# Delta rule: the products for T and for its transpose signalled apart, VectorE's other steps between masks and updates, B kept in PSUM

## The chip, the cores and the metric

The kernel runs on one core of a Trainium2 chip. The metric is the device time of one launch in microseconds (us), as the median of the runs. Below, PE is TensorE, DVE is VectorE, ACT is ScalarE, POOL is GpSimd, and SP is the queue that issues most DMAs.

## The reference, cut to what matters

The kernel computes one encoder layer: projections, a gated delta rule (4 heads of 128) and stick-breaking attention side by side, an output projection, and a mixture of experts, for 2048 prompt tokens and 32 sample tokens. The change lies in the delta rule alone. There the reference solves a unit lower triangular system for every block of tokens:

```python
lower = jnp.where(strict, jnp.einsum('bhnid,bhnjd->bhnij', kbeta, kc) * decay, 0.0)
rhs = jnp.concatenate([vc * bc[..., None], kbeta * jnp.exp(gc)[..., None]], axis=-1)
sol = lax.linalg.triangular_solve(lower, rhs, left_side=True, lower=True, unit_diagonal=True)
u, w = sol[..., :dv], sol[..., dv:]
attn = jnp.where(incl, jnp.einsum('bhnid,bhnjd->bhnij', qc, kc) * decay, 0.0)
```

Block by block, with the state s, v_new = u - w s, o = q s + attn v_new, and s becomes s a + k^T v_new (q and k with their decays). The output o is normalised per head (RMSNorm with a gain) and multiplied by a gate z.

## The kernel before, in words

The stage is the function `delta` (L835). Its turn 0 handles the 32 sample tokens, and its turns 1 to 16 each handle one tile of 128 prompt tokens (a block of the kernel is 128 tokens, not 64). Each engine has its own program, and each runs strictly in the order written there; the engines meet by counters that a `Line` names step by step (`then_inc`, and `done(...)` for the wait). One turn does the following.

- **Solving.** With L the lower matrix of one head, T = (1 + L)^-1 is built in levels. DVE makes LT, the transpose of L (`b_lower`, L1244); PE transposes it back into the PSUM bank P2[0] (L1105); DVE masks that to B (L1250, written to SBUF) and forms T = ident - B (L1252). POOL makes the transposed start from LT with two operations of its own: BT (L1403) and TT = ident - BT (L1405).
- **A level** (six of them, l = 1 to 6; `level` of PE at L1110 and of DVE at L1261) works on the four heads in two halves of two heads. PE multiplies L by T into P1[half] (L1117, "LT"); DVE masks that to M (L1266, "m"); PE multiplies T by M and the transpose of M by TT, alternating by head, into P2[half] (L1126, L1127, one signal "TLT" for a half); DVE subtracts both from T and TT (L1272, L1273, one signal "T" for a half). Level 6 needs TT alone.
- **Between levels.** PE, after levels 2, 3 and 4, does work of the next turn: the eight transposes of `a_rows` (L1043), `a_sums` (L1052 to L1062) and `a_decay` (L1070). DVE, after level l and ahead of the masks of level l + 1, does: after 1 `c_norm` (L1296) and `a_decays` (L1219), after 2 `c_gain` (L1301), after 3 `a_norms` (L1224 to L1229), after 4 `c_gate` (L1309), after 5 `a_rows` (kn L1237, qn L1238).
- **Using T.** u (L1142) and wT (L1146) from TT, then wS, qS, aV and kV with the state S; woven into them are the transposes of the next turn (L1076), and after them its products kk and kq (L1097, L1101). On DVE: vn (L1278), LT of the next turn, the row sums of o squared (L1283), B and T of the next turn, then `c_state` (S += ..., L1289, and a small scaling, L1291) and `b_weights` (AT, L1257).
- **POOL's queue** in a turn: gm and r (L1367, L1371), dm, kb, qd, vb, kbe, the decay of S (L1415), kd, the small e_all (L1398), BT, TT, and last the reciprocal root for the output norm (L1420), which waits for the scaling of `c_state`.
- **SP's queue** in a turn: the load of the next tile, then, after the gate step, z, keys, values and a fill of an unrelated DRAM buffer with zeros. After turn 0 the state goes out by a DMA, and DVE clears S when that has landed.

Each matrix product of two 128x128 fp32 tiles is two PE instructions in the trace.

The order of PE in a level before:

```python
for h in (2 * half, 2 * half + 1):
    if l < LEVELS - 1:
        nc.tensor.matmul(P2[half][0:n, 0, h % 2, 0:n], TT[...], M[...], start=True, stop=True)
    mm = nc.tensor.matmul(P2[half][0:n, 1, h % 2, 0:n], M[...], TT[...], start=True, stop=True)
mm.then_inc(pe_b.sem, pe_b.did(f"TLT{l}{half}"))
```

Of the kernel before, what the change touches and what calls it, by code (L numbers as in the profile page):

```python
# [24 lines left out]
P = 128  # L25
# [809 lines left out]
def delta(nc, g):  # L835
# [21 lines left out]
                + [f"{a}{l}{h}" for l in range(1, LEVELS) for a in ("LT", "TLT") for h in range(2)])  # L857
    act_b = Line(g.sem("steps_act_b"), ["knT", "kbT", "qnT", "qdT"])
    dve_b = Line(g.sem("steps_dve_b"), ["LT", "B0", "T0", "AT"] + [f"{a}{l}{h}" for l in range(1, LEVELS) for a in ("m", "T") for h in range(2)])
# [8 lines left out]
    with ExitStack() as life:  # L868
# [20 lines left out]
        LT, AT, T, TT, B, BT = (g.sb("d_" + n, [P, H, P], at=life) for n in ("LT", "AT", "T", "TT", "B", "BT"))  # L889
# [39 lines left out]
        with nc.Block() as block:  # L929
# [106 lines left out]
            def _(pe):  # L1036
# [71 lines left out]
                def level(turn, l):  # L1108
                    later, n, tile, at = shape(turn)
                    for half in range(2):  # L1110
                        if l == 1:
                            done(pe, dve_b, turn, "T0")
                            done(pe, pool_b, turn, "T0T")
                        else:
                            done(pe, dve_b, turn, f"T{l - 1}{half}")
                        for h in (2 * half, 2 * half + 1):
                            mm = nc.tensor.matmul(P1[half][0:n, h, 0:n], LT[0:n, h, 0:n], T[0:n, h, 0:n], start=True, stop=True)  # L1117
                        mm.then_inc(pe_b.sem, pe_b.did(f"LT{l}{half}"))
                    for half in range(2):
                        done(pe, dve_b, turn, f"m{l}{half}")  # L1120
                        if l == 1 and half == 1:

                            done(pe, act_b, turn, "qdT")
                        for h in (2 * half, 2 * half + 1):
                            if l < LEVELS - 1:
                                nc.tensor.matmul(P2[half][0:n, 0, h % 2, 0:n], TT[0:n, h, 0:n], M[0:n, h, 0:n], start=True, stop=True)  # L1126
                            mm = nc.tensor.matmul(P2[half][0:n, 1, h % 2, 0:n], M[0:n, h, 0:n], TT[0:n, h, 0:n], start=True, stop=True)  # L1127
                        mm.then_inc(pe_b.sem, pe_b.did(f"TLT{l}{half}"))

                def body(turn, follows):  # L1130
# [5 lines left out]
                    done(pe, dve_b, turn, f"T{LEVELS - 1}1")  # L1136
# [54 lines left out]
            def _(dve):  # L1191
# [39 lines left out]
                def a_rows(turn):  # L1231
# [5 lines left out]
                    V.tensor_tensor(kn[0:n], X[1][0:n], heads(r[0:n, H:2 * H], n), ALU.mult).then_inc(dve_a.sem, dve_a.did("kn"))  # L1237
                    V.tensor_tensor(qn[0:n], X[0][0:n], heads(r[0:n, 0:H], n), ALU.mult).then_inc(dve_a.sem, dve_a.did("qn"))  # L1238
# [7 lines left out]
                def b_begin(turn):  # L1246
                    later, n, tile, at = shape(turn)
                    done(dve, pe_b, turn, "L")
                    L_rows = P2[0][:].rearrange("p a b n -> p (a b) n")
                    V.tensor_tensor(B[0:n, :, 0:n], L_rows[0:n, :, 0:n], g.level[0:n, 0:1, 0:n].to_broadcast([n, H, n]), ALU.mult).then_inc(dve_b.sem, dve_b.did("B0"))  # L1250
                    done(dve, dve_b, turn, "B0")
                    V.tensor_tensor(T[0:n, :, 0:n], g.ident[0:n, 0:n].unsqueeze(1).to_broadcast([n, H, n]), B[0:n, :, 0:n], ALU.subtract).then_inc(dve_b.sem, dve_b.did("T0"))  # L1252
# [6 lines left out]
                def level(turn, l):  # L1259
                    later, n, tile, at = shape(turn)  # L1260
                    for half in range(2):  # L1261
                        hh = slice(2 * half, 2 * half + 2)
                        done(dve, pe_b, turn, f"LT{l}{half}")
                        if l == 1:
                            done(dve, pool_b, turn, "T0T")
                        V.tensor_tensor(M[0:n, hh, 0:n], P1[half][0:n, hh, 0:n], g.level[0:n, l:l + 1, 0:n].to_broadcast([n, 2, n]),  # L1266
                                        ALU.mult).then_inc(dve_b.sem, dve_b.did(f"m{l}{half}"))
                    for half in range(2):
                        hh = slice(2 * half, 2 * half + 2)
                        done(dve, pe_b, turn, f"TLT{l}{half}")  # L1270
                        if l < LEVELS - 1:
                            V.tensor_tensor(T[0:n, hh, 0:n], T[0:n, hh, 0:n], P2[half][0:n, 0, :, 0:n], ALU.subtract)  # L1272
                        V.tensor_tensor(TT[0:n, hh, 0:n], TT[0:n, hh, 0:n], P2[half][0:n, 1, :, 0:n], ALU.subtract).then_inc(dve_b.sem, dve_b.did(f"T{l}{half}"))  # L1273
# [11 lines left out]
                def c_state(turn):  # L1285
                    later, n, tile, at = shape(turn)
                    done(dve, pe_c, turn, "kV")
                    done(dve, pool_c, turn, "S_dec")
                    V.tensor_tensor(S[:], S[:], X[3][:], ALU.add).then_inc(dve_c.sem, dve_c.did("state"))  # L1289
                    done(dve, dve_c, turn, "o_sum")  # L1290
                    V.tensor_scalar(osn[0:n], oss[0:n], 1.0 / DD, EPS, ALU.mult, ALU.add).then_inc(dve_c.sem, dve_c.did("o_eps"))  # L1291

# [18 lines left out]
                def body(turn, follows):  # L1311
                    later, n, tile, at = shape(turn)
                    for l in range(1, LEVELS):
                        level(turn, l)

                        if later and l in (1, 2, 4):
                            {1: c_norm, 2: c_gain, 4: c_gate}[l](turn - 1)

                        if follows and l in (1, 3, 5):
                            {1: a_decays, 3: a_norms, 5: a_rows}[l](turn + 1)  # L1320
# [9 lines left out]
                    if not later:  # L1330

                        dve.wait_ge(s_sout, 16)
                        V.memset(S[:], 0.0).then_inc(s_fresh, 1)

                def start(turn):
                    a_decays(turn)
                    a_norms(turn)
                    a_rows(turn)
                    b_lower(turn)
                    b_begin(turn)  # L1340
                    b_weights(turn)

                def end():
                    c_norm(g.TILES)
                    c_gain(g.TILES)
                    c_gate(g.TILES)
# [1294 lines left out]
```

## Time and profile before

| what | value |
|---|---|
| median of 3 runs | 3790.07 us (3787.09 to 3793.56) |
| the profiled execution, its own time | 3794.25 us |
| span of the profiled execution | 3791.9 us |
| PE busy over the span | 3230.5 us (85%) |
| DVE, ACT, POOL busy | 1341.3, 936.7, 801.2 us |
| mean granted clock of PE | 0.935 of full speed |
| the delta stage | from about 988 to 1640 us of the span |

The profile is of one execution; the span is the stretch between its first and last instruction. Busy times are unions of instruction times on an engine. A row of the timeline merges neighbouring instructions of one line and gives start, duration, engine, line, what is written and read, their count, and in brackets how long the engine sat idle before and what ended that. The granted clock is 1.00 at 2.4 GHz and 0.50 at 1.2 GHz.

### The profile page before, as it was taken

Reading aid. Unit: us, or ns where it says so; the run is one execution under the profiler, and the core shown is the slowest. Engines: PE = TensorE matmul, PEld = TensorE weight load, DVE = VectorE, ACT = ScalarE, POOL = GpSimd, SP = SyncE. Lnnn points to the kernel's source line nnn. Section 1 sums busy time; section 2 is a strip of 40 time slices with the busy share of each in tenths; the row PEclk is TensorE's granted clock in tenths of the full one; section 3 lists DMA queues with packets and bytes.
Section 4 is the critical chain, followed back from the end, with each engine's and each line's share of the span. In section 5 each row is a group of like instructions: output and inputs, shape, how many; then the busy total and the mean of one; then the engine's idle time right before and its main releaser. Section 6 shows DMA issues by size and latency. Waiting matters only on the chain. (4 is left out here: it accounts for less than half of the span.)

```text
span 3791.9 us, 59791 instructions
## 1 busy us (share of the span) xinstructions
PE 3230.5 (85%) x22007; PEld 2128.2 (56%) x22008; DVE 1341.3 (35%) x2564; ACT 936.7 (25%) x1995; POOL 801.2 (21%) x826
## 2 busy tenths in 40 slices
PE   7999999899688888867777777999599999899960
PEld 3454544687477777744544443555366666566640
DVE  2203021130365656546666664323411111011126
ACT  1111111110111111136666664232011111011111
POOL 0000000000233333336555553000000000000014
PEclk9999999999699999979899998999699999999985
DMA  8121221111122222210000020333568758946358
GB/s 309 61 86 64 76 78 59 48 42 49 32 95 84 90 90 85 86 57 23 15 12 12 7 91 22 118 114 113 222 248 309 274 215 300 396 161 249 111 174 299
DMA packets 240665, 471.51 MB, mean 124 GB/s; under 512 B 20298, under 2 KB 79378, under 8 KB 240546
## 3 DMA queue, kind: packets, MB, share of 16 engines
q1 hardware_dynamic: 185224, 345.67, 25.8%
q10 hardware_dynamic: 43548, 85.72, 6.2%
q0 software_dynamic: 11776, 38.58, 3.0%
q8 instruction: 71, 1.16, 0.1%
q14 instruction: 46, 0.38, 0.0%
HBM read 354.76 MB, written 115.15 MB: 124 GB/s over the span
## 5 line engine op out<-in xcount | busy, mean ns | idle before, releaser
L601 PE MATMUL p_pm<-hT,w_in 128*128 128x512 f32 (+1 forms) x1600 | 570.0, 518 | 9.7 <-issue 8.1
L601 PEld LDWEIGHTS p_pm<-hT,w_in 128*128 128x128 f32 x1600 | 305.6, 192 | 268.7 <-issue 241.1
L1765 POOL TENSOR_TENSOR a_A<-a_prod,a_A 128x512 f32<-128x512 f32 (+4 forms) x328 | 334.8, 1023 | 303.9 <-DVE a_prod L1708 297.6
L2423 DVE TENSOR_TENSOR e_h_<-e_sg,e_pu 128x128 f32<-128x128 f32 x162 | 46.7, 288 | 802.2 <-PE e_pu L2313 802.2
L1577 PE MATMUL a_z<-keysT,a_qin 64*128 64x512 f32 (+4 forms) x656 | 176.5, 612 | 170.1 <-DVE a_prod L1708 163.2
L2313 PE MATMUL e_pg<-e_wg,e_xT 128*64 128x256 f32 x2592 | 300.5, 385 | 19.0 <-DMA e_wu<-in_w_up 17.9
L2313 PE MATMUL e_pu<-e_wu,e_xT 128*64 128x128 f32 x5184 | 296.7, 273 | 0.0
L2325 PE MATMUL e_py<-e_wd,e_hT 128*64 128x512 f32 x1296 | 296.0, 598 | 0.0
L2313 PEld LDWEIGHTS e_pu<-e_wu,e_xT 128*64 128x64 f32 x5184 | 288.6, 137 | 11.7
L2313 PEld LDWEIGHTS e_pg<-e_wg,e_xT 128*64 128x64 f32 x2592 | 188.8, 139 | 152.5 <-issue 71.2
L2298 POOL DMA_INDIRECT e_x_<-h_d,e_idx_ x82 | 77.5, 946 | 907.1 <-DVE e_idx_ L2414 860.3
L1889 PE MATMUL x_po_<-w_out,x_mT 128*128 128x512 f32 (+1 forms) x544 | 244.1, 603 | 7.7 <-ACT x_mT L1932 7.7
L1708 DVE TENSOR_TENSOR_SCAN a_prod<-a_z,a_prod,a_fresh 128x512 f32<-128x512 f32 (+3 forms) x192 | 207.1, 1080 | 114.7 <-ACT a_z L1635 114.2
L611 PE MATMUL p_pm<-w_in,hT 128*128 128x260 f32 (+3 forms) x816 | 241.0, 455 | 0.0
L1586 PEld LDWEIGHTS a_tr<-ident,a_A 128*128 128x128 f32 (+1 forms) x1104 | 133.1, 155 | 116.7 <-issue 106.0
L611 PEld LDWEIGHTS p_pm<-w_in,hT 128*128 128x128 f32 (+1 forms) x816 | 151.4, 187 | 82.9 <-issue 64.5
L1708 DVE TENSOR_TENSOR_SCAN a_prod<-a_z,a_fresh 128x512 f32<-128x512 f32 (+4 forms) x136 | 148.6, 1095 | 111.3 <-ACT a_z L1635 111.0
L1649 ACT COPY a_AT<-a_tr 128x512 f32<-128x512 f32 (+4 forms) x246 | 127.0, 516 | 225.4 <-PE a_tr L1586 225.3
L1586 PE MATMUL a_tr<-ident,a_A 128*128 128x128 f32 (+1 forms) x1104 | 178.1, 306 | 2.8 <-POOL a_A L1765 2.8
L1117 PE MATMUL d_p<-d_T,d_LT 128*128 128x128 f32 (+1 forms) x816 | 131.9, 303 | 52.0 <-DVE d_T L1252 37.1
L1642 ACT ACTIVATE a_A<-a_z 128x512 f32<-128x512 f32 (+4 forms) x328 | 175.5, 535 | 1.1 <-PE a_z L1577 1.1
L1889 PEld LDWEIGHTS x_po_<-w_out,x_mT 128*128 128x128 f32 (+1 forms) x544 | 98.7, 186 | 130.8 <-issue 120.0
(328 smaller groups left out, 4217.6 us busy)
## 6 DMA issues: line engine op xcount, KB each, us to landing
e_wg<-in_w_gate SPq DMA_DIRECT2D x32, 2048.0 KB, 9.6
e_wu<-in_w_up SPq DMA_DIRECT2D x32, 2048.0 KB, 15.1
e_wd<-in_w_down SPq DMA_DIRECT2D x32, 2048.0 KB, 17.5
y_d<-d_zero SPq DMA_DIRECT2D x16, 1536.0 KB
y_d<-e_y_ ACTq DMA_DIRECT2D x162, 128.0 KB, 4.9
w_later<-in_w_ada SPq DMA_DIRECT2D x16, 1024.0 KB, 5.5
w_in<-in_w_in SPq DMA_DIRECT2D x6, 2048.0 KB, 20.0
conv_d<-conv_out ACTq DMA_DIRECT2D x48, 256.0 KB, 2.0
```

The lines of the kernel that those rows point to most:

```text
L601: mm = nc.tensor.matmul(out[:, 0:n], w[:, k, col:col + P], hT[:, k, a:a + n], start=(k == 0), stop=(k == KT - 1))
L611: mm = nc.tensor.matmul(out[0:n, 0:size], hT[:, k, t * P:t * P + n], w[:, k, col:col + size], start=(k == 0), stop=(k == KT - 1))
L1117: mm = nc.tensor.matmul(P1[half][0:n, h, 0:n], LT[0:n, h, 0:n], T[0:n, h, 0:n], start=True, stop=True)
L1577: nc.tensor.matmul(Z[i % 2][e][0:n, 0:W], q_in[turn % 2][half, j, 0:n], KT[half, j, first * P:first * P + W], start=True, stop=True, tile_ ...
L1586: tr = nc.tensor.transpose(TR[e][:, k, 0:n], A[i % 3][e][0:n, k * P:(k + 1) * P], g.ident[0:n, 0:n])
L1642: nc.scalar.activation(beta[i % 3][e][0:n, 0:W], Z[i % 2][e][0:n, 0:W], ACT.Sigmoid, scale=SCALE).then_inc(s_beta[e], 1)
L1649: nc.scalar.copy(AT[i % 2][e][:].rearrange("p (k n) -> p k n", n=P)[:, 0:blocks, 0:n], TR[e][:, 0:blocks, 0:n]).then_inc(s_ev[e], 1)
L1708: V3.tensor_tensor_scan(backward(prod[0:n, head, left:right]), backward(keep[i % 2][e][0:n, 0:W]), backward(fresh[0:n, 0:W] if gi else fre ...
L1765: G_.tensor_tensor(A[i % 3][e][0:n, 0:W], prod[0:n, head, left + 1:right + 1], beta[i % 3][e][0:n, 0:W], ALU.mult).then_inc(s_a[e], 1)
L1889: mm = nc.tensor.matmul(p_o[0:n, c * 512:(c + 1) * 512], mT[:, k, 0:n], w[:, k, c * 512:(c + 1) * 512], start=(k == 0), stop=(k == KT - 1))
L2313: mm = nc.tensor.matmul(out[c * RB:(c + 1) * RB, 0:n], lhs, w[:, c * HF + col:c * HF + col + n], start=start, stop=stop, tile_position=(0, ...
L2325: mm = nc.tensor.matmul(p_y[c * RB:(c + 1) * RB, :], hT[:, f % HFT, f // HFT, :], wd[:, buf, f, c * HD:(c + 1) * HD], start=(f == 0), stop ...
```

## The change: what it does, and the diff

PE's level writes the first products to P2[half], slot 0. The products for T ("MT") go to P2[half], slot 1, for both halves, each half with a signal of its own; after them the products for TT ("MTT") go to P1[half], again a signal for each half. The next level's first products wait for T alone, and the products MT wait for TT of the level before as well as for the mask. The first level's first products wait for T of the start (DVE) and no longer for TT of the start (POOL); MT of level 1 waits for that.

DVE's level does both masks, then the steps handed to it as `between`, then T of both halves, then TT of both halves. `c_state` of the turn before and `b_weights` of this turn move into level 1, `a_decays` and `c_norm` into level 2, `c_gain` and `c_gate` into level 3, `a_norms` into level 4, kn into level 5, qn into level 6. The clearing of S moves into `c_state`. The SBUF tile B is gone: the mask writes in place in PSUM, and T = ident - B reads it there.

```diff
                 def level(turn, l):        # PE
                     for half in range(2):
-                        if l == 1:
-                            done(pe, dve_b, turn, "T0")
-                            done(pe, pool_b, turn, "T0T")
-                        else:
-                            done(pe, dve_b, turn, f"T{l - 1}{half}")
+                        done(pe, dve_b, turn, "T0" if l == 1 else f"T{l - 1}{half}")
                         for h in (2 * half, 2 * half + 1):
-                            mm = nc.tensor.matmul(P1[half][0:n, h, 0:n], LT[...], T[...], start=True, stop=True)
+                            mm = nc.tensor.matmul(P2[half][0:n, 0, h % 2, 0:n], LT[...], T[...], start=True, stop=True)
                         mm.then_inc(pe_b.sem, pe_b.did(f"LT{l}{half}"))
                     for half in range(2):
                         done(pe, dve_b, turn, f"m{l}{half}")
+                        if l > 1:
+                            done(pe, dve_b, turn, f"TT{l - 1}{half}")
+                        elif half == 0:
+                            done(pe, pool_b, turn, "T0T")
+                        if l < LEVELS - 1:
+                            for h in (2 * half, 2 * half + 1):
+                                mm = nc.tensor.matmul(P2[half][0:n, 1, h % 2, 0:n], TT[...], M[...], start=True, stop=True)
+                            mm.then_inc(pe_b.sem, pe_b.did(f"MT{l}{half}"))
+                    for half in range(2):
                         for h in (2 * half, 2 * half + 1):
-                            if l < LEVELS - 1:
-                                nc.tensor.matmul(P2[half][0:n, 0, h % 2, 0:n], TT[...], M[...], start=True, stop=True)
-                            mm = nc.tensor.matmul(P2[half][0:n, 1, h % 2, 0:n], M[...], TT[...], start=True, stop=True)
-                        mm.then_inc(pe_b.sem, pe_b.did(f"TLT{l}{half}"))
+                            mm = nc.tensor.matmul(P1[half][0:n, h, 0:n], M[...], TT[...], start=True, stop=True)
+                        mm.then_inc(pe_b.sem, pe_b.did(f"MTT{l}{half}"))
...
                 def b_begin(turn):        # DVE
-                    V.tensor_tensor(B[0:n, :, 0:n], L_rows[...], g.level[...], ALU.mult)
+                    V.tensor_tensor(L_rows[...], L_rows[...], g.level[...], ALU.mult)
-                    V.tensor_tensor(T[0:n, :, 0:n], g.ident[...], B[...], ALU.subtract)
+                    V.tensor_tensor(T[0:n, :, 0:n], g.ident[...], L_rows[...], ALU.subtract)
...
-                def level(turn, l):
+                def level(turn, l, between):
+                    halves = [(half, slice(2 * half, 2 * half + 2)) for half in range(2)]
+                    for half, hh in halves:
                         done(dve, pe_b, turn, f"LT{l}{half}")
-                        V.tensor_tensor(M[0:n, hh, 0:n], P1[half][0:n, hh, 0:n], g.level[...], ALU.mult)
+                        V.tensor_tensor(M[0:n, hh, 0:n], P2[half][0:n, 0, :, 0:n], g.level[...], ALU.mult)
+                    for step in between:
+                        step()
+                    if l < LEVELS - 1:
+                        for half, hh in halves:
+                            done(dve, pe_b, turn, f"MT{l}{half}")
+                            V.tensor_tensor(T[0:n, hh, 0:n], T[0:n, hh, 0:n], P2[half][0:n, 1, :, 0:n], ALU.subtract)
+                    if l == 1:
+                        done(dve, pool_b, turn, "T0T")
+                    for half, hh in halves:
+                        done(dve, pe_b, turn, f"MTT{l}{half}")
+                        V.tensor_tensor(TT[0:n, hh, 0:n], TT[0:n, hh, 0:n], P1[half][0:n, hh, 0:n], ALU.subtract)
...
+                    level(turn, 1, step(True, b_weights, now) + step(later, c_state, before))
+                    level(turn, 2, step(follows, a_decays, after) + step(later, c_norm, before))
+                    level(turn, 3, step(later, c_gain, before) + step(later, c_gate, before))
+                    level(turn, 4, step(follows, a_norms, after))
+                    level(turn, 5, step(follows, a_keys, after))
+                    level(turn, 6, step(follows, a_queries, after))
                     c_values(turn)
                     if follows:
                         b_lower(turn + 1)
                     c_sums(turn)
                     if follows:
                         b_begin(turn + 1)
-                    c_state(turn)
-                    if follows:
-                        b_weights(turn + 1)
```

## Rows read from the trace of the kernel before

**Rows 1.** Busy time by stretch; the delta stage (columns: the page's engines, PEclk, DMA).

```profile
988.00:1640.00 652.00, 547.68 (x4181) 502.29 (x4178) 382.50 (x873) 98.00 (x207) 232.90 (x221) 0.92 0.25 84
```

**Rows 2.** PE's waits, 1298.9 to 1633 us: total us, times, longest.

```profile
PE d_p L1117 <- DVE d_T L1252: 23.8, 9, 2.7
```

**Rows 3.** Timeline of one turn, from B to the first product of level 1.

```profile
1336.83 1.26 POOL L1403 TENSOR_TENSOR d_BT<-d_LT,level 128x512 f32<-128x512 f32 x1 [0.51 <-DVE d_LT L1244]
...
1337.50 0.69 DVE L1250 TENSOR_TENSOR d_B<-d_p,level 128x512 f32<-128x512 f32 x1 [0.16 <-PE d_p L1105]
1338.17 1.26 POOL L1405 TENSOR_TENSOR d_TT<-ident,d_BT 128x512 f32<-128x512 f32 x1
1338.22 1.75 DVE L1252 TENSOR_TENSOR d_T<-ident,d_B 128x512 f32<-128x512 f32 x1
...
1340.11 2.07 PE L1117 MATMUL d_p<-d_T,d_LT 128*128 128x128 f32 x8 [2.65 <-DVE d_T L1252]
```

**Rows 4.** Timeline, turn 1: T's start and TT's start.

```profile
1033.47 0.69 DVE L1252 TENSOR_TENSOR d_T<-ident,d_B 128x512 f32<-128x512 f32 x1
1033.55 1.74 POOL L1405 TENSOR_TENSOR d_TT<-ident,d_BT 128x512 f32<-128x512 f32 x1
```

**Rows 5.** Timeline: the later transposes, then level 3 of the same turn.

```profile
1348.37 1.04 PE L1043 MATMUL d_x<-ident,d_ct 128*128 128x128 f32 x8
...
1349.24 1.06 PE L1117 MATMUL d_p<-d_T,d_LT 128*128 128x128 f32 x8
...
1349.89 0.87 DVE L1266 TENSOR_TENSOR d_m<-d_p,level 128x256 f32<-128x256 f32 x2
...
1350.37 0.49 PE L1126 MATMUL d_p<-d_m,d_TT 128*128 128x128 f32 x2
...
1351.56 0.42 DVE L1272 TENSOR_TENSOR d_T<-d_T,d_p 128x256 f32<-128x256 f32 x1 [0.80 <-PE d_p L1127]
...
1351.90 0.42 DVE L1273 TENSOR_TENSOR d_TT<-d_TT,d_p 128x256 f32<-128x256 f32 x1
```

**Rows 6.** Timeline: first product of level 6, and u, in the same turn.

```profile
1361.01 0.71 PE L1117 MATMUL d_p<-d_T,d_LT 128*128 128x128 f32 x4
...
1365.27 1.15 PE L1142 MATMUL d_x<-d_vb,d_TT 128*128 128x128 f32 x8 [0.68 <-DVE d_TT L1273]
```

**Rows 7.** Busy time by stretch, with PEclk: after T's wait, the rest, turn 0.

```profile
1340.00:1343.40 3.40, 3.29 (x15) 3.24 (x16) 2.10 (x5) 0.00 (x0) 1.01 (x1) 0.51 0.00 0
1343.40:1365.00 21.60, 18.89 (x149) 17.09 (x148) 16.40 (x41) 2.49 (x6) 5.99 (x5) 1.00 0.25 83
1001.50:1019.00 17.50, 15.85 (x163) 13.76 (x164) 8.84 (x40) 2.51 (x6) 5.54 (x5) 0.50 0.18 46
```

**Rows 8.** DVE by shape, 1298.9 to 1633 us: busy us, mean ns, idle before.

```profile
L1301 DVE TENSOR_TENSOR d_og<-d_o,d_gain 128x512 f32<-128x512 f32 x9 | 6.2, 684 | 0.0
L1224 DVE TENSOR_REDUCE d_ss<-d_sq 128x8 f32<-128x1024 f32 x8 | 9.7, 1212 | 0.0
```

**Rows 9.** ACT by shape, 1640 to 2340 us: a_z lies in PSUM, a_A in SBUF.

```profile
L1642 ACT ACTIVATE a_A<-a_z 128x512 f32<-128x512 f32 x224 | 135.2, 604 | 0.0
L1635 ACT ACTIVATE a_z<-a_z 128x512 f32<-128x512 f32 x224 | 130.4, 582 | 7.1
```

**Rows 10.** POOL by shape, 1298.9 to 1633 us.

```profile
L1371 POOL TENSOR_TENSOR d_r<-d_ssn,minus_half 128x8 f32<-128x8 f32 x8 | 13.1, 1637 | 60.5 <-DVE d_ssn L1229 60.5
L1420 POOL TENSOR_TENSOR d_orr<-d_osn,minus_half 128x4 f32<-128x4 f32 x9 | 9.1, 1009 | 11.7 <-DVE d_osn L1291 11.7
```

**Rows 11.** PE's timeline in the attention stage: two gaps.

```profile
1703.72 1.13 PE L1577 MATMUL a_z<-keysT,a_qin 64*128 64x512 f32 x4 [1.52 <-DVE a_prod L1708]
1799.79 0.92 PE L1577 MATMUL a_z<-keysT,a_qin 64*128 64x384 f32 x4 [1.78 <-DVE a_prod L1708]
```

**Rows 12.** Busy time by stretch behind those two gaps, with PEclk.

```profile
1703.70:1707.10 3.40, 2.74 (x22) 1.59 (x22) 2.49 (x3) 3.21 (x7) 2.13 (x2) 1.00 0.02 5
1800.70:1804.10 3.40, 3.40 (x25) 3.06 (x24) 2.93 (x5) 1.83 (x4) 1.93 (x3) 0.50 0.00 0
```

More of the change, by code:

```diff
@@ L856, in delta @@
     pe_b = Line(g.sem("steps_pe_b"), ["knT", "kbT", "qnT", "qdT", "kk", "kq", "L"]
-                + [f"{a}{l}{h}" for l in range(1, LEVELS) for a in ("LT", "TLT") for h in range(2)])
+                + [f"{a}{l}{h}" for l in range(1, LEVELS) for a in (("LT", "MT", "MTT") if l < LEVELS - 1 else ("LT", "MTT")) for h in range(2)])
     act_b = Line(g.sem("steps_act_b"), ["knT", "kbT", "qnT", "qdT"])
-    dve_b = Line(g.sem("steps_dve_b"), ["LT", "B0", "T0", "AT"] + [f"{a}{l}{h}" for l in range(1, LEVELS) for a in ("m", "T") for h in range(2)])
+    dve_b = Line(g.sem("steps_dve_b"), ["LT", "B0", "T0", "m10", "m11", "AT", "T10", "T11", "TT10", "TT11"]
+                 + [f"{a}{l}{h}" for l in range(2, LEVELS) for a in (("m", "T", "TT") if l < LEVELS - 1 else ("m", "TT")) for h in range(2)])
     pool_b = Line(g.sem("steps_pool_b"), ["D", "kb", "qd", "vb", "kbe", "kd", "e_all", "B0T", "T0T"])
@@ L1110, in level @@
                     for half in range(2):
-                        if l == 1:
-                            done(pe, dve_b, turn, "T0")
-                            done(pe, pool_b, turn, "T0T")
-                        else:
-                            done(pe, dve_b, turn, f"T{l - 1}{half}")
+                        done(pe, dve_b, turn, "T0" if l == 1 else f"T{l - 1}{half}")
+                        if l == 1 and half == 1:
+                            done(pe, act_b, turn, "qdT")
                         for h in (2 * half, 2 * half + 1):
-                            mm = nc.tensor.matmul(P1[half][0:n, h, 0:n], LT[0:n, h, 0:n], T[0:n, h, 0:n], start=True, stop=True)
+                            mm = nc.tensor.matmul(P2[half][0:n, 0, h % 2, 0:n], LT[0:n, h, 0:n], T[0:n, h, 0:n], start=True, stop=True)
                         mm.then_inc(pe_b.sem, pe_b.did(f"LT{l}{half}"))
@@ L1237, in a_rows, with a_queries @@
                     V.tensor_tensor(kn[0:n], X[1][0:n], heads(r[0:n, H:2 * H], n), ALU.mult).then_inc(dve_a.sem, dve_a.did("kn"))
+                def a_queries(turn):
+                    later, n, tile, at = shape(turn)
                     V.tensor_tensor(qn[0:n], X[0][0:n], heads(r[0:n, 0:H], n), ALU.mult).then_inc(dve_a.sem, dve_a.did("qn"))
@@ L1291, in c_state @@
                     V.tensor_scalar(osn[0:n], oss[0:n], 1.0 / DD, EPS, ALU.mult, ALU.add).then_inc(dve_c.sem, dve_c.did("o_eps"))
+                    if not later:
+                        dve.wait_ge(s_sout, 16)
+                        V.memset(S[:], 0.0).then_inc(s_fresh, 1)
                 def c_norm(turn):
@@ L1312, in body, with step @@
                     later, n, tile, at = shape(turn)
[L1313 to L1320, printed above, removed]
+                    before, now, after = turn - 1, turn, turn + 1
+                    def step(when, what, which):
+                        return [lambda: what(which)] if when else []
+                    level(turn, 1, step(True, b_weights, now) + step(later, c_state, before))
[4 more added lines that the diff above has]
+                    level(turn, 6, step(follows, a_queries, after))
                     c_values(turn)
@@ L1337, in start @@
                     a_norms(turn)
-                    a_rows(turn)
+                    a_keys(turn)
+                    a_queries(turn)
                     b_lower(turn)
                     b_begin(turn)
-                    b_weights(turn)
                 def end():
+                    c_state(g.TILES)
                     c_norm(g.TILES)
```

33 lines of the change are left out of this document (10 added, 23 removed).

## The prediction

> **What bounds the kernel now.** I read the busy time by stretch first. The delta stage is 652 us of the span, and PE works in 548 of them, at a mean granted clock of 0.92 [rows 1]. No engine is full there, so the stage is a chain, and the question is what PE waits for. The view of PE's waits names one large item: before the first product of a turn's level 1, PE waits for T, 9 times in 9 turns, 23.8 us in all, 2.65 us each [rows 2].
>
> The timeline shows why [rows 3]. T = ident - B takes 1.75 us on DVE, though the mask before it, a product of the same shape, takes 0.69 us. It starts 0.05 us behind POOL's TT and ends 0.54 us after that. In turn 1 the order was the other way round: T started 0.08 us ahead of POOL, took 0.69 us, and POOL's operation took 1.74 us instead of 1.26 [rows 4]. Both read two SBUF operands, and whichever starts second waits. The mask ran from 1337.50 to 1338.19 beside POOL's BT (1336.83 to 1338.09) and kept its 0.69 us: one of its operands is in PSUM [rows 3].
>
> Next I read one level, and then the whole solving part [rows 5, 6]. From the first product of level 1, at 1340.11 [rows 3], to u, at 1365.27, pass 25.16 us. Behind the long wait the clock is 0.51 for 3.40 us, then 1.00 up to u, although PE waits there too, 0.68 us ahead of u [rows 6, 7].
>
> **The change part by part.** The profiled execution took 3794.25 us, 2.35 more than its span and 4.2 (0.11%) above the median of the runs, 3790.07. The saving is summed against it and then taken off the median.
>
> *B in PSUM, T from it.* T no longer has two SBUF operands. Its cost lies between 0.68 us (the same shape from SBUF with POOL quiet, [rows 8]) and today's 1.75. I take 0.69, since the mask is the nearest row: it too had one PSUM operand and ran beside POOL. The mask now writes to PSUM, which no DVE row shows. The nearest pair is on ACT: the same shape takes 0.582 us into PSUM and 0.604 into SBUF [rows 9]. I take no difference, with bounds of -0.02 and +0.1 us a turn, under 2 us in all. T is ready 1.75 - 0.69 = 1.06 us sooner. POOL's TT still ends at 1339.43 [rows 3]; PE's first products no longer wait for it, and MT of level 1, which does, comes only 1.13 us after them, at about 1340.1. So the whole 1.06 us counts.
>
> The row says that a PSUM operand costs DVE 0.692 against 0.684 us, 8 ns [rows 3, 8]. The Trainium skill ("VectorE: DVE Perf Modes", the section on the TRN2 errata) gives a fixed part of 58 cycles from SBUF and 120 from PSUM, which speaks against leaving B there: 62 cycles at its 0.96 GHz are some 65 ns, an estimate, and the saving would be 1 us smaller over 16 turns. The sum goes by the row.
>
> *A level.* From the rows of level 3: eight PE instructions (four heads) take 0.87 us, so 0.11 each; the first mask starts 0.65 us after the first product; the masks take 0.87 us; PE's next products start 1.13 us after the first [rows 5]. They then run for 16 x 0.11 + 0.10 (a first product after a wait is slower; an estimate: T could start 1.19 us after them, 0.88 of it for eight instructions, leaving 0.1 and 0.2 for the results to arrive). Before, PE then waited for T and TT of a half, which DVE made one after the other. Now MT of both halves comes first, so T is made while MTT runs, and the next products follow MTT at once: a level is 1.13 + 1.86 = 3.0 us. DVE's operations follow each other at 0.34 us for 0.42 us of duration [rows 5], so neighbours overlap by 0.08.
>
> *What DVE does between, and what hides it.* The masks end at 1.52. T of half 0 (0.42, and 0.06 to PE) has to start by 2.5 if nothing else of PE lies between the levels, and by 3.4 if an insert of some 0.9 does. That leaves 1.0 or 1.9 us for `between`. By level:
> - 1: AT and S, 0.68 each as a product of this shape, and one of four columns, below 0.2 by its size (an estimate): T starts at 2.7, and the level takes 3.2, 0.2 over. TT of both halves then delays the masks of level 2 by 0.2.
> - 2: two steps, 0.8; PE has the eight transposes (0.87). Hidden. 3.0 + 0.2 + 0.9 = 4.1.
> - 3: gain and gate, 1.4; PE has ten instructions of `a_sums`, 1.1. Hidden. 4.1.
> - 4: the sum of squares, 1.21 [rows 8], and two small ones; PE has eight instructions. Hidden. 3.9.
> - 5: kn, 0.68. Hidden without an insert. 3.0.
> - 6: TT alone, so eight products: they are there at 1.13 + 0.10 + 0.88 + 0.2 = 2.3; qn ends at 2.1 in their shadow, TT of both halves at 2.8, u at 2.9.
>
> Together 21.2 us, against 25.16 now: 4.0 saved. Before, the same DVE steps stood ahead of the masks, most of them in PE's way; kn and qn before level 6 show it: that level takes 4.26 us [rows 6].
>
> *Waits that the order brings.* The output norm of level 2 now follows one level behind `c_state`; in between POOL makes the root, 1.01 us [rows 10]. By the schedule above the scaling ends 2.8 us into level 1 and POOL about 1.2 later, at 4.0; the norm's turn comes at 3.2 + 0.9 + 0.9 = 5.0, 1 us to spare. Behind it on DVE stand T and TT of level 2, and on POOL, behind the root, the mask gm, wanted only in level 4. kn needs the other root, 1.64 us [rows 10]: it is asked for 2.9 us into level 4 (3.9 long), ready at about 4.8, and wanted at 3.9 + 1.5: 0.6 to spare. T in level 5 has 0.4 more. A late root costs its excess alone. On SP's queue the loads behind the gate step leave one level sooner, and the next tile's load right after, each most of a turn ahead of its reader. On ACT the store of the gated output moves with it. From u to the next B nothing changes.
>
> *The sum.* 4.0 + 1.06, some 5.0 us a turn. Fifteen turns: 75. Turn 1 had no long T, and its first level now holds the clearing of S behind a DMA: 2.5, between 0 and 5. Turn 0 (32 rows, at clock 0.50 throughout [rows 7]): 2, between 0 and 5. That is 80 with PE at full clock.
>
> *The clock.* Today each turn pays for a low stretch behind the 2.65 us gap [rows 7]. The gap becomes about 1.5 us. In the attention stage a gap of 1.52 us was followed by a clock of 1.00, one of 1.78 by 0.50 [rows 11, 12]. So 1.5 is near the edge. In a low stretch MT and MTT of level 1 take 1.7 us longer, of which DVE's steps hide 0.3: 1.4 a turn. I take 4 of 16 turns, 6 us; the bounds are 0 and 22. The saving is 74 us: **3716 us** from the median.
>
> **The rivals.**
> 1. *The low stretch stays in every turn.* For it: the gap is close to 1.78, and the start of level 1 has a second, short gap before MT. Against it: 1.52 stayed at 1.00. The saving is 80 - 22 = 58: 3732 us.
> 2. *T does not do what the change says of it*: with one operand in PSUM it still waits for POOL, up to 1.75 us. Then the 1.06 goes, the gap stays at 2.6 and with it the low stretch, so 4.0 - 1.4 = 2.6 a turn, some 40 us: 3750. Against it: the mask's 0.69 beside POOL.
> 3. *A root or another step comes late* by 1 us more than I drew, in both places: T waits in levels 2 and 5, and about 0.5 us a turn is lost, 8 us: 3724. Inside the range.
> 4. *Slower: PE falls to the low clock and does not leave it.* The place is levels 1 to 3; turn 0 shows 17.5 us at 0.50 although PE is busy for 15.85 of them [rows 7]. Three stretches of 3.40 us, at 1.4 to 1.7 each, eat the 5.0 saved; from the fourth on a turn is slower than now. At 0.50 all through, a turn's 246 PE instructions (by the code 136 in the levels, 84 from u to L, 26 of the next turn between levels) last 27 us more; with some 7 of it hidden in waits a turn is 15 us over today's, and 15 turns give 4015 us. Against it: after the wait PE was busy for 3.29 of 3.40 us and rose, and the new levels have shorter gaps than the old.
>
> **How the numbers follow.** The forecast has 0.60, rival 1 0.20, rival 2 0.10, rival 3 0.06, and the slower one 0.04. The low end, 3700, is the full 80 (3710) and 10 more, if turns 0 and 1 gain all of a turn and DVE overlaps more. The high end, 3745, takes in rivals 1 and 3 together (3740) and the PSUM bounds; beyond it lie rivals 2 and 4, 0.14. Of a time about 0.2% (7.6 us) can be told from no change. Every case but the fourth is faster by far more: faster 0.94; the same 0.02 and slower 0.04, from the fourth and from what I did not see.
>
> **What would show it.** T of the start at about 0.69 us beside POOL's TT, and PE's gap before level 1 at 1.5; T's start 0.3 us after the first MT of a level ends on PE, with MTT running, and the next level's first product with no wait but in level 1; levels 5 and 6 at 3.0 and 2.9 us; a turn of about 33 us from vn to vn; PEclk of the stage at 0.97 or more. It is wrong if T keeps 1.75 us, if DVE shows waits for POOL's roots, or if each turn has stretches at 0.50.

## The result, and the profile after

| | before | after |
|---|---|---|
| median of the runs, us | 3791.61 (3787.09 to 3793.56) | 3724.19 (3721.71 to 3729.89) |
| profiled execution, us | 3794.25 | 3721.99 |
| span, us | 3791.9 | 3719.6 |
| delta stage, us | 658.0 | 596.9 |

The median before is now of four runs, one more than in the table ahead of the prediction. The ratio is 0.9826, with a 95% interval of 0.9809 to 0.9843: 67 us saved. The forecast was 3716, 8 us less, and the measurement lies in its range. The stage is counted from PE's first transposes of d_ct to the first transposes of the attention's keys. The two rows that mark it in the changed kernel, from PE's timeline:

```profile
982.27 1.46 PE L1044 MATMUL d_x<-ident,d_ct 128*32 128x128 f32 x6 [22.00 <-DMA d_ct<-conv_d]
...
1579.18 1.11 PE L1572 MATMUL a_tr<-ident,a_og 128*128 128x128 f32 x4 [9.69 <-DMA a_og<-in_cache_k]
```

So the stage gave 61.1 us. The other 6 of the pair lie in stages whose code is the same: the projection ahead of it took 987.4 us before and 982.3 after, the attention behind it (to the routing) 1018.7 and 1012.6. In a second trace of the changed kernel (e10, below) these were 985.3 and 1016.3, and over all traces of this document the attention took from some 1005 us (e9) to some 1020 (e5). They vary by themselves; by the stage, of which the kernel before has one trace, the change is worth 61 to 62 us.

Busy time by stretch (columns as in [rows 1]). First the whole stage in the kernel before: it ends at 1645.42, so the "1640" of the table ahead and the window of [rows 1] are some 5 us short. Then, of the changed kernel, the stage, 3.4 us behind the start of level 1 in two turns, and three turns between them and after.

```profile
987.41:1645.42 658.01, 548.27 (x4182) 502.71 (x4182) 383.59 (x876) 98.59 (x207) 233.89 (x223) 0.92 0.25 85
982.30:1579.20 596.90, 520.30 (x4183) 483.38 (x4183) 371.04 (x876) 98.56 (x207) 233.25 (x223) 0.95 0.29 93
1270.50:1273.90 3.40, 3.40 (x18) 3.40 (x18) 2.54 (x8) 0.00 (x0) 1.01 (x1) 0.50 0.00 0
1304.60:1308.00 3.40, 3.25 (x28) 2.96 (x27) 3.32 (x9) 0.00 (x0) 1.01 (x1) 1.00 0.00 0
1273.90:1372.90 99.00, 88.24 (x725) 82.48 (x724) 63.89 (x148) 17.25 (x36) 40.47 (x38) 1.00 0.32 103
```

PE has the same work as before, in 61 us less (4182 instructions; the wider window of the second row takes in one more). The clock behind the start of level 1, which [rows 7] show for one turn of before, was at its lower level (0.50, 1.2 GHz) in 14 of the turns 2 to 16 there. Now it is in 5 of them, and in the other 10 it stays at 1.00 (2.4 GHz).

PE's waits from 1261.5 to 1566 us (us in total, times, longest), to be held against [rows 2]:

```profile
PE d_p L1117 <- DVE d_T L1259: 13.6, 9, 1.5
PE d_x L1146 <- DVE d_TT L1283: 6.0, 9, 0.7
PE d_p L1131 <- DVE d_m L1271: 5.5, 9, 0.7
```

The wait for T fell from 2.65 us a turn to 1.51. Inside the levels, apart from small waits, one is left that the prediction did not have: the third row, 0.6 us a turn, in front of L1131, the products for TT. The timeline of one turn shows both, the start and the last level:

```profile
1303.11 1.27 POOL L1416 TENSOR_TENSOR d_TT<-ident,d_BT 128x512 f32<-128x512 f32 x1
1303.17 0.69 DVE L1259 TENSOR_TENSOR d_T<-ident,d_p 128x512 f32<-128x512 f32 x1
1303.91 1.16 PE L1117 MATMUL d_p<-d_T,d_LT 128*128 128x128 f32 x8 [1.51 <-DVE d_T L1259]
...
1306.21 1.06 PE L1131 MATMUL d_p<-d_TT,d_m 128*128 128x128 f32 x8
1306.71 0.74 DVE L1278 TENSOR_TENSOR d_T<-d_T,d_p 128x256 f32<-128x256 f32 x2
1307.17 1.16 PE L1117 MATMUL d_p<-d_T,d_LT 128*128 128x128 f32 x8
...
1311.34 1.06 PE L1117 MATMUL d_p<-d_T,d_LT 128*128 128x128 f32 x8
...
1315.45 1.14 PE L1117 MATMUL d_p<-d_T,d_LT 128*128 128x128 f32 x8
...
1319.51 1.06 PE L1117 MATMUL d_p<-d_T,d_LT 128*128 128x128 f32 x8
...
1322.59 1.06 PE L1117 MATMUL d_p<-d_T,d_LT 128*128 128x128 f32 x8
1323.24 0.87 DVE L1271 TENSOR_TENSOR d_m<-d_p,level 128x256 f32<-128x256 f32 x2
...
1324.24 1.15 PE L1131 MATMUL d_p<-d_TT,d_m 128*128 128x128 f32 x8 [0.59 <-DVE d_m L1271]
...
1326.08 1.15 PE L1146 MATMUL d_x<-d_vb,d_TT 128*128 128x128 f32 x8 [0.68 <-DVE d_TT L1283]
```

T takes 0.69 us beside POOL's TT, where [rows 3] had 1.75. The rows of L1117 are the levels' first products, and none but the first waits in this turn: T's updates (L1278) end while the products for TT (L1131) run. From 1303.91 to u at 1326.08 pass 22.17 us, where [rows 3, 6] had 25.16.

### The profile page after: what moved, and what is told of

Read it like the earlier page. It is cut to its first block and busy times, and to the rows that moved or that the text cites. A ratio compares the mean times of both kernels' runs of the same rounds, so it can differ in the third digit from the quotient of the medians.

```text
span 3719.6 us, 60067 instructions
## 1 busy us (share of the span) xinstructions
PE 3191.0 (86%) x22007; PEld 2103.2 (57%) x22008; DVE 1328.5 (36%) x2564; ACT 936.8 (25%) x1995; POOL 802.0 (22%) x826
## 5 line engine op out<-in xcount | busy, mean ns | idle before, releaser
L1588 PEld LDWEIGHTS a_z<-keysT,a_qin 64*128 64x128 f32 (+1 forms) x656 | 55.9, 194 | 206.7 <-issue 198.0
## 6 DMA issues: line engine op xcount, KB each, us to landing
e_wd<-in_w_down SPq DMA_DIRECT2D x32, 2048.0 KB, 17.5
```

Of the source, the lines that this page charges most:

```text
L1588: nc.tensor.matmul(Z[i % 2][e][0:n, 0:W], q_in[turn % 2][half, j, 0:n], KT[half, j, first * P:first * P + W], start=True, stop=True, tile_ ...
```

## The experiments

A turn is measured from one vn to the next. The mean is last start less first start, over 16; the row of vn, before and after (mean of one, and the starts):

```profile
L1278 DVE COPY d_vn<-d_x x17: 679/692/692, 1026.2 to 1633.0; 128x512 f32<-128x512 f32 x16, 32x512 f32<-32x512 f32 x1
```

```profile
L1288 DVE COPY d_vn<-d_x x17: 678/692/692, 1019.6 to 1566.7; 128x512 f32<-128x512 f32 x16, 32x512 f32<-32x512 f32 x1
```

37.93 and 34.19 us. "Plain" is a turn without a stretch at 1.2 GHz behind its start; the last column counts the turns of 2 to 16 that have such a stretch ("double": two of them in one turn). The kernel before had medians of 3791.15 (e1 to e4), 3791.95 (e5 to e8) and 3790.11 (e9 to e11) beside them. Since the other stages vary by some us, small edits are judged by the stage.

| kernel | median, us | ratio to before, 95% | stage | plain turn | turns with a stretch |
|---|---|---|---|---|---|
| before | 3791.61 | | 658.0 | 36.54 (one) | 14, two double |
| changed | 3724.19 | 0.9826 [0.9809, 0.9843] | 596.9 | 33.65 | 5 |
| e1 B in SBUF | 3752.72 | 0.9897 [0.9875, 0.9919] | 620.0 | 34.7 | 12, one double |
| e2 B in PSUM alone | 3780.82 | 0.9976 [0.9962, 0.9989] | 650.8 | none | 15 |
| e3 wait for TT | 3739.36 | 0.9864 [0.9841, 0.9887] | 609.0 | 34.51 | 2 |
| e4 steps back | 3768.39 | 0.994 [0.9918, 0.9963] | 635.9 | 35.54 | 8, two double |
| e5 last level split | 3722.76 | 0.9809 [0.9794, 0.9823] | 587.9 | 33.20 | 4 |
| e6 AT in level 2 | 3726.4 | 0.9833 [0.9819, 0.9848] | 595.7 | 33.37 | 6 |
| e7 PE kept busy | 3722.33 | 0.9811 [0.9798, 0.9825] | 590.2 | 33.65 | 0 |
| e8 e5 to e7 together | 3713.94 | 0.9795 [0.9781, 0.9808] | 577.9 | 32.92 | 0 |
| e9 alternate again | 3731.35 | 0.9847 [0.9827, 0.9867] | 598.2 | 33.78 | 3 |
| e10 changed, again | 3730.98 | 0.9843 [0.9822, 0.9863] | 595.6 | 33.65 | 4 |
| e11 e8 again | 3713.45 | 0.9801 [0.9783, 0.9819] | 578.1 | 32.92 | 0 |

**e1: B back in SBUF, the rest as changed.**

```diff
-V.tensor_tensor(L_rows, L_rows, level, ALU.mult)
-V.tensor_tensor(T, ident, L_rows, ALU.subtract)
+V.tensor_tensor(B, L_rows, level, ALU.mult)
+V.tensor_tensor(T, ident, B, ALU.subtract)
```

> The changed kernel with B back in an SBUF tile; all else as changed. Theory (T's start is on the path, and POOL is what it waits for): T takes 1.75 us again, PE's gap ahead of level 1 is 2.6 instead of 1.5 us, every turn has a low stretch of the clock instead of every third. A turn without a low stretch is 33.65 us and one with it 35.00 in the changed kernel, so turns become 33.65 + 1.06 + 1.35 = 36.1 us, about 29 us in all: 3753 us. Rival (what stands between POOL's TT and MT hides T's start): turns stay at 33.65 to 35.00, 3724 us.

DVE by shape (busy us, mean ns, idle before), then the timeline of one start:

```profile
L1259 DVE TENSOR_TENSOR d_T<-ident,d_B 128x512 f32<-128x512 f32 x9 | 15.8, 1758 | 0.3
```

```profile
1314.41 1.26 POOL L1416 TENSOR_TENSOR d_TT<-ident,d_BT 128x512 f32<-128x512 f32 x1
1314.46 1.76 DVE L1259 TENSOR_TENSOR d_T<-ident,d_B 128x512 f32<-128x512 f32 x1
```

The stage grows by 23 us. With B in SBUF T is again 1.76 us behind a TT that starts 0.05 us ahead of it, and the stretches at 1.2 GHz come back in 12 turns of 15: 1.06 us directly, and the clock on top. That this is contention of two operations that both read SBUF shows in three rows: 1758 ns here, 688 with one operand in PSUM beside the same POOL operation, and 684 with both in SBUF and POOL quiet [rows 8]. The Trainium skill ("SBUF — State Buffer", section "Who interferes with whom") says that a DVE instruction with two SBUF inputs contends with a GpSimd instruction that reads SBUF and one with at most one input there, outside the modes that use both of its ports, does not; the trace agrees.

**e2: B in PSUM alone, in the kernel before.** The same edit the other way round, on the kernel before.

> The kernel before with B left in PSUM, and nothing else of the change. Theory: T takes 0.69 us, but the first products of level 1 still wait for POOL's TT too, which ends 0.54 us ahead of the old T, so PE starts 0.5 us sooner, the gap is 2.1 us and the low stretch stays in every turn: 8 us less than before, 3783 us. Rival (this part brings the whole 1.06 us alone, and ends the low stretches): 1.06 + 1.35 a turn, 3753 us.

The timeline of one start:

```profile
1292.41 1.27 POOL L1405 TENSOR_TENSOR d_TT<-ident,d_BT 128x512 f32<-128x512 f32 x1
1292.47 0.69 DVE L1252 TENSOR_TENSOR d_T<-ident,d_p 128x512 f32<-128x512 f32 x1
...
1293.74 0.49 PE L1117 MATMUL d_p<-d_T,d_LT 128*128 128x128 f32 x2 [2.04 <-POOL d_TT L1405]
```

T is fast here too, and little comes of it: the first products stand behind a wait for TT as well, which ends 0.54 us ahead of the old T. The stage gains 7 us, the median 10. The same part is worth 23 in the changed kernel, where PE asks for T alone. The parts don't add: this one needs the split of the signals in level 1.

**e3: the next products wait for TT of their half.**

```diff
-done(pe, dve_b, turn, "T0" if l == 1 else f"T{l - 1}{half}")
+done(pe, dve_b, turn, "T0" if l == 1 else f"TT{l - 1}{half}")
```

> The changed kernel, but from level 2 on the first products of a level wait for TT of the level before as well as for T, as they did before; the order of PE's work stays. Theory (the signal of its own matters where PE has no other work between levels): level 2 starts 0.65 us later, level 6 0.3 us, the other levels hide it: 1.0 us a turn, 15 us: 3739 us. Rival 1 (the order of PE's work alone brings the gain): 3724 us. Rival 2 (every level waits 0.6): 3 us a turn, 3770 us.

PE's waits (1261.5 to 1580 us) have a row that the changed kernel's have not:

```profile
PE d_p L1117 <- DVE d_TT L1283: 4.8, 8, 0.7
```

A plain turn is 0.86 us longer, the stage 12 us, although it has three stretches fewer. With the products in the new order TT is the last thing to be ready, and the wait for it shows where PE has no insert (work of the next turn) behind a level: level 1 takes 3.93 us instead of 3.26, level 5 3.35 instead of 3.08.

**e4: DVE's other work back where it was**, behind the updates of a level instead of between masks and updates.

```diff
-level(turn, 1, step(True, b_weights, now) + step(later, c_state, before))
-level(turn, 2, step(follows, a_decays, after) + step(later, c_norm, before))
...
+steps = {1: step(later, c_norm, before) + step(follows, a_decays, after), 2: step(later, c_gain, before), ...}
+for l in range(1, LEVELS):
+    level(turn, l, [])
+    for s in steps[l]:
+        s()
...
+c_state(turn)
+if follows:
+    b_weights(turn + 1)
```

> The changed kernel with DVE's other steps at the places they had before: behind both updates and ahead of the next masks, the state and AT ahead of level 1's masks. Theory: level 1 and the masks of level 2 0.7 us later, the masks of level 4 0.3, those of level 6 1.25 (kn and qn), the other two hidden by PE's transposes: 2.25 us a turn, 34 us: 3758 us. Rival (DVE has room, the place does not matter once T is early): 3724 us.

PE's waits (1261.5 to 1600 us), then the timeline of a last level:

```profile
PE d_p L1127 <- DVE d_m L1271: 15.7, 29, 0.7
PE d_p L1131 <- DVE d_m L1271: 14.0, 9, 1.6
```

```profile
1307.66 1.06 PE L1117 MATMUL d_p<-d_T,d_LT 128*128 128x128 f32 x8
...
1308.20 0.68 DVE L1241 TENSOR_TENSOR d_kn<-d_x,d_r 128x512 f32<-128x512 f32 x1
1308.80 0.68 DVE L1245 TENSOR_TENSOR d_qn<-d_x,d_r 128x512 f32<-128x512 f32 x1
1309.40 0.75 DVE L1271 TENSOR_TENSOR d_m<-d_p,level 128x256 f32<-128x256 f32 x2
...
1310.28 1.15 PE L1131 MATMUL d_p<-d_TT,d_m 128*128 128x128 f32 x8 [1.56 <-DVE d_m L1271]
```

This is the largest part: 39 us of the stage. kn and qn stand ahead of the masks, which are ready to start at 1308.31 (0.65 after the first product) and start at 1309.40. Plain turns are 1.9 us longer (2.25 were expected), and 10 low stretches come with them, which the expectation left out. The 22 us that this kernel still has over the one before are about what T's start is worth in e1.

**e5: in level 6 the products of half 0 ahead of the wait for half 1's mask.**

```diff
 for half in range(2):
     done(pe, dve_b, turn, f"m{l}{half}")
...
+    else:
+        transposed(l, half, n)
```

> The changed kernel, but in level 6 the products for TT of half 0 come right behind the mask of half 0; before, they stood behind the wait for the mask of half 1. Theory (that wait is the 0.6 us by which level 6 missed its 2.9): 0.5 us a turn less, 8 us: 3716 us, and the products of level 6 start 1.13 us behind its first products instead of 1.65. Rival (level 6 is set by qn on DVE or by TT's updates): no change, 3724 us.

The timeline of a level 6:

```profile
1291.56 1.06 PE L1122 MATMUL d_p<-d_T,d_LT 128*128 128x128 f32 x8
1292.21 0.87 DVE L1277 TENSOR_TENSOR d_m<-d_p,level 128x256 f32<-128x256 f32 x2
1292.76 1.16 PE L1111 MATMUL d_p<-d_TT,d_m 128*128 128x128 f32 x8
...
1294.60 0.59 PE L1152 MATMUL d_x<-d_vb,d_TT 128*128 128x128 f32 x3 [0.68 <-DVE d_TT L1289]
```

The products for TT start 1.20 us after the first ones instead of 1.65, and level 6 takes 3.04 us instead of 3.49. A plain turn is 0.45 shorter, the stage 9. The median moved by 1.4 only: in the profiled run the projection took 987.2 us where the changed kernel took 982.3, and the attention some 1020 against 1012.6. So the row that was left over in PE's waits was a wait of the program's order: level 6 has no products for T, and both masks were asked for ahead of the first product.

**e6: the weights AT in level 2 instead of level 1.**

```diff
-level(turn, 1, step(True, b_weights, now) + step(later, c_state, before))
-level(turn, 2, step(follows, a_decays, after) + step(later, c_norm, before))
+level(turn, 1, step(later, c_state, before))
+level(turn, 2, step(follows, a_decays, after) + step(True, b_weights, now) + step(later, c_norm, before))
```

> The changed kernel, but AT is made in level 2 instead of level 1, ahead of the norm. Theory (DVE's three steps are what level 1 runs over its time by, and what holds the masks of level 2): level 1 3.1 instead of 3.26 us, the masks of level 2 start 0.65 instead of 0.86 us behind the products: 0.35 us a turn, 6 us: 3718 us. Rival (level 2 gets too much: T of level 2 then comes later than PE's eight transposes hide): 3724 us or above.

Busy time by stretch behind three starts in a row:

```profile
1274.00:1277.40 3.40, 3.40 (x19) 3.40 (x18) 2.10 (x6) 0.00 (x0) 1.01 (x1) 0.50 0.00 0
1308.00:1311.40 3.40, 3.25 (x29) 3.04 (x27) 3.26 (x9) 0.00 (x0) 1.01 (x1) 1.00 0.00 0
1342.30:1345.70 3.40, 3.40 (x18) 3.40 (x17) 2.06 (x7) 0.00 (x0) 1.01 (x1) 0.50 0.00 0
```

Level 1's excess goes, and a plain turn is 0.28 shorter, 4 us in 15. But a turn with the low stretch takes 35.00 us in both kernels (there DVE's steps were hidden), and the stretch now comes in every second turn, 6 times where it came 5 times (4 in e10). So the clock costs 6 x 1.63 = 9.8 us instead of 6.6, and the stage gains 1.2, which is no more than the 1.3 between two traces of the changed kernel (596.9, and 595.6 in e10).

**e7: PE kept busy while it waits for T.** Four transposes whose results nobody reads, 0.44 us at this clock, ahead of the wait. No part of the computation is left out.

```diff
+if l == 1:
+    for h in range(H):
+        nc.tensor.transpose(X[0][0:n, h, 0:n], LT[0:n, h, 0:n], g.ident[0:n, 0:n])
```

> The changed kernel with four more transposes of LT on PE, into a bank that nobody reads before it is overwritten, in the gap ahead of level 1: 0.44 us of added work in a gap of 1.5 us. Theory (the gap alone lets the clock fall, in every third turn, at 1.35 us each): no low stretch but the one behind the clearing of S in turn 1: 5 x 1.35 = 7 us less, 3717 us. Rival (the clock falls for other reasons, or the filler delays level 1's products): 3724 us or above.

The turns' stretch in this kernel, and the start of a turn on PE's timeline:

```profile
1170.00:1560.00 390.00, 353.06 (x2892) 329.84 (x2890) 257.11 (x599) 63.45 (x133) 152.96 (x144) 1.00 0.31 101
```

```profile
1301.09 0.60 PE L1113 MATMUL d_x<-ident,d_LT 128*128 128x128 f32 x4
...
1302.77 1.16 PE L1120 MATMUL d_p<-d_T,d_LT 128*128 128x128 f32 x8 [1.08 <-DVE d_T L1262]
```

PE idles for 1.08 us instead of 1.51, the clock is 1.00 throughout, and a plain turn has not changed. The stage is 6.7 us shorter, which is what five stretches cost (35.00 less 33.65, 1.35 each, in a whole turn). The median moved by 2 only: the combining stage of the profiled run took 129.0 us where the changed kernel took 124.6, and the attention 1016.1 against 1012.6.

**e8: the three edits together.** The diffs of e5, e6 and e7.

> The three edits of the runs beside it together. Theory (they act at three places of the same chain and add up): 33.65 - 0.5 - 0.35 = 32.8 us a turn, no low stretch: 3724 - 8 - 6 - 7 = 3703 us. Rival (with the rest shorter one of the waits for POOL's roots comes out, the norm's or kn's): 3710 us or above, and DVE shows waits for POOL.

A plain turn is 32.92 us (33.65 less 0.45 less 0.28), there is no low stretch, and the stage is 19 us shorter: 11 from 15 turns at 0.73, the 6.7 of e7, and 1.4 from turns 0 and 1. The median is 3713.94, faster than both kernels, but not the 3703 expected: the stage gave 19 of the 21 drawn, and in this trace the projection and the attention took some 10 us more than in the changed kernel's first. The rival's sign, DVE waiting for POOL's roots, is not there.

**e9: the products alternate by head again, with one signal for a half**, DVE making T and TT of a half one after the other as it did before; B in PSUM and DVE's steps stay as changed.

```diff
-for h: matmul(P2[half][1], TT, M)     # MT of this half, then signal MT
-for half, for h: matmul(P1[half], M, TT)     # MTT of both, signal MTT
+for h: matmul(P2[half][1], TT, M); matmul(P1[half], M, TT)     # then one signal
...
-done(pe, dve_b, turn, "T0" if l == 1 else f"T{l - 1}{half}")
+done(pe, dve_b, turn, "T0" if l == 1 else f"TT{l - 1}{half}")
```

> The changed kernel with the products and their signals as they were: by half, the products for T and TT alternating by head, one signal for a half, T and TT of a half updated together, and the next products waiting for that; B in PSUM and DVE's steps between masks and updates stay as changed. This order also gives level 6 the products of half 0 right behind their mask, worth 0.45 us a turn. Theory (two PE inserts and DVE's steps hide most of what the split saves; it counts only in levels 1 and 5, which have no insert behind them, 0.15 and 0.36 us): the two nearly cancel, turns of 33.7 us, 3724 us. Rival (the split shortens every level by the 0.4 us between 3.4 and 3.0): 5 x 0.4 - 0.45 = 1.6 us a turn, 3748 us.

PE's timeline of one turn, the first products of the levels and u:

```profile
1307.76 1.16 PE L1117 MATMUL d_p<-d_T,d_LT 128*128 128x128 f32 x8 [1.51 <-DVE d_T L1254]
...
1311.36 1.37 PE L1117 MATMUL d_p<-d_T,d_LT 128*128 128x128 f32 x8 [0.25 <-DVE d_TT L1276]
...
1315.35 1.06 PE L1117 MATMUL d_p<-d_T,d_LT 128*128 128x128 f32 x8
...
1323.38 1.21 PE L1117 MATMUL d_p<-d_T,d_LT 128*128 128x128 f32 x8
...
1326.51 0.71 PE L1117 MATMUL d_p<-d_T,d_LT 128*128 128x128 f32 x4
...
1327.95 1.39 PE L1126 MATMUL d_p<-d_TT,d_m 128*128 128x128 f32 x8
1330.05 1.15 PE L1141 MATMUL d_x<-d_vb,d_TT 128*128 128x128 f32 x8 [0.71 <-DVE d_TT L1276]
```

With this edit, which undoes the split of the products that gives the change its name, a plain turn is only 0.13 us longer. Level 1 takes 3.60 us instead of 3.26, but level 2 only 3.99 instead of 4.17; the levels 3 and 4 are 0.14 shorter together, 5 and 6 0.05 longer each. Where PE has an insert, behind levels 2 to 4, T and TT are there in time in either order.

But the 0.13 is not the price of the split alone, for the edit also brings back something else: in level 6 the products of half 0 stand right behind their mask, as they did before and as in e5. Here they start 1.44 us behind the first products, where the changed kernel has 1.65. Beside e5, which has the split and this order in level 6, a plain turn is 0.58 us longer, and level 6 takes 3.54 us instead of 3.04. The stages have unequal numbers of low stretches; with these taken out (an estimate from the turns' lengths), e9 is some 4 us over the changed kernel and some 12 over e5. In the last turn, where no work of a next turn lies between the levels, the split is worth 1.5 us: 32.26 here against 30.76 in e7 and e10. So the 12 us of e3 belong to the split order with the old signal, not to the old signal by itself.

**e10, e11: the changed kernel and e8, once more side by side.**

> The changed kernel unchanged, on the chip of the runs beside it. Theory (outside the delta stage the time of a stage differs between executions of the same code by up to 10 us, mostly in projection and attention; the delta stage does not): delta stage 594 to 600 us, the median between 3719 and 3730 us. Rival (the 6 us that attention was shorter behind the changed stage come from the change): attention again about 1013 us, not 1016 to 1020.

> The version with the three edits once more, beside the changed kernel on one chip. Theory: the delta stage is 578 us, 19 less than the changed kernel's, and the time 10 to 19 us less, about 3709 us. Rival (the gain of the stage is lost outside it): within 6 us of the changed kernel.

Stages of 595.6 and 578.1 us against 596.9 and 577.9 before: the stage repeats within 1.3 us. The medians, 3730.98 and 3713.45, are 17.5 apart (with the first of each, 3724.19 and 3713.94, it is 10); so e8's version beats the changed kernel by 10 to 17.5 us, and the stage says 17.5 to 19. The changed kernel's median lies 1 us above what was expected of it, e11's 4 above.

## Why the prediction was right, and where it was not

**The start of level 1** came as drawn. T takes 0.69 us (688 ns as a mean of nine) beside POOL, the first products no longer wait for POOL, and PE's gap is 1.51 us for 1.5. The mask written into PSUM takes 700 ns instead of 692, within the bounds. By DVE's groups of the changed kernel:

```profile
L1257 DVE TENSOR_TENSOR d_p<-d_p,level 128x512 f32<-128x512 f32 x9 | 6.3, 700 | 1.4 <-PE d_p L1106 1.4
L1259 DVE TENSOR_TENSOR d_T<-ident,d_p 128x512 f32<-128x512 f32 x9 | 6.2, 688 | 0.3
```

By the rule of the Trainium skill that the prediction weighed ("VectorE: DVE Perf Modes", the TRN2 errata) T from PSUM would have been some 65 ns longer, an estimate, than one from SBUF; it is 4 ns longer than the 684 of [rows 8], so no run here shows it.

**The levels.** Drawn: 3.2, 4.1, 4.1, 3.9, 3.0 and 2.9 us, 21.2 in all. Measured, from the timeline above: 3.26, 4.17, 4.11, 4.06, 3.08 and 3.49, 22.17. Five of the six are within 0.16. The step that failed is "6: TT alone, so eight products: they are there at 1.13 + 0.10 + 0.88 + 0.2": the 1.13 was read from a level in which PE multiplies one half while DVE masks the other [rows 5]. In level 6 the line that does so, the products for T, is left out, and the loop asks for both masks first; the products start at 1.65. e5 turned this one wait round and got the 0.45 us back; 0.14 of the 0.59 stays.

**The sum.** From the starts of vn, turns 2 to 16 took 566.8 us before (37.8 each) and 508.4 after. With no low stretch they would have taken 501.9 (14 plain turns of 33.65, and the last of 30.76 as in e7): 65 us, 4.3 a turn, where 75 (5.0) was drawn. The levels of the turn drawn fell short by 0.97, of which level 6 is 0.59, and T's start gave 0.08 more; and the kernel before lost more to the clock in some of its turns than in the one that the prediction read. The remaining stretches take back 6.5 (drawn 6). Turn 1 gave 1.25 (drawn 2.5), turn 0 1.5 (drawn 2): 65 - 6.5 + 1.25 + 1.5 = 61.2, for 61.1 measured. So the change is worth 61, not 74, and the forecast came within 8 us partly since stages that are not touched gave 6 in this pair.

**The clock.** The gap came out at the 1.5 us drawn, a stretch costs 1.35 us where 1.4 was drawn, and 5 of the turns 2 to 16 have one, where 4 of 16 were taken. That the number fits is partly luck: it was chosen between bounds of 0 and 22 us, not worked out, and what decides in which turn the clock falls stays open (last section). The kernel before did not pay in each turn, as the prediction has it, but in 14 of 15. The mean clock of the stage is 0.95, not the 0.97 or more forecast; it is 0.96 even in e7, which has no stretch left in these turns, so what turns 0 and 1 cost was left out of that sign.

**The rivals.** The low stretch does not stay in every turn (rival 1): the windows above. T is not held by POOL (rival 2): 0.69. DVE shows no wait for a root (rival 3). The clock rises again behind each low stretch (rival 4): 1.00 for 99 us behind 1273.9.

**Which part carries it.** Taken away one at a time from the changed kernel: DVE's steps 39 us (e4), B in PSUM 23 (e1); some 8 us of each are stretches at 1.2 GHz that come back (an estimate from the turns' lengths). B in PSUM alone brings 7 (e2). The split with its signals, low stretches taken out, brings some 4 us as the change has it and some 12 where level 6 takes half 0 first (e9 against e5). The prediction put the levels' gain on both the split and the steps, without dividing it. The runs divide it: behind levels 2 to 4, with the steps between masks and updates and PE's inserts there, T and TT are ready in time in either order. What the split saves in the other levels, the change for the most part gave up again by the wait for both masks in level 6, which the kernel before did not have.

## What to carry to other kernels

When an engine's side work can stand anywhere in a chain, put it behind the step that the other engine waits for (here the masks) and ahead of the one whose inputs are not there yet (the updates); this was worth more than splitting the signals (39 us of the stage against 4 to 12). On an engine that runs in order, look for a wait that stands ahead of work that doesn't need it, above all in a loop's last pass, where a branch that hid it is left out. And when one operand can stay in PSUM beside a GpSimd operation that reads SBUF, T's 1758 against 688 ns is the price of not doing so.

## What was not expected of the hardware

The same gap does not always cost the clock. In the changed kernel PE idles 1.51 to 1.52 us ahead of level 1 in every turn, and the granted clock fell to its lower level behind some of these gaps only: in turns 2 to 16 behind 5 of 15 in one execution and 4 in another (e10), mostly every third turn; behind 6 with turns of 33.37 us, every second one (e6), 4 with 33.20 (e5), 3 with 33.78 (e9), 2 with 34.51 (e3). A turn shorter by 0.28 us had more low stretches, not fewer, and one shorter by 0.45 did not. What decides among equal gaps was not settled. With the gap at 1.08 us (e7, e8, e11) none was left in turns 2 to 16. One low start of the changed kernel, from PE's timeline:

```profile
1268.91 1.16 PE L1117 MATMUL d_p<-d_T,d_LT 128*128 128x128 f32 x8 [1.52 <-DVE d_T L1259]
...
1271.84 1.92 PE L1131 MATMUL d_p<-d_TT,d_m 128*128 128x128 f32 x8
```

The products for TT take 1.92 us here, and 1.06 in the turn at 1303.91 above, behind a gap of 1.51.
